# Recurrent heads of a two-layer block: sigmoid one pair ahead, outputs two by two, gate applied behind the output product

## What was changed

Step s now does on ACT the exponential of f and both halves of the sigmoid of pair s + 1, on PE the f products of pair s + 2 (one direction early in the step, one late), and product with sigma (kg) and query decay (qg) of pair s itself. Outputs come in two groups of two blocks per head. The v products are spread over steps -2 to 2, and the later adaLN slices run one step earlier. The loop runs from step -2 to step 21 instead of -1 to 24. The output weights are loaded by POOL in two casting DMAs during step 18, straight into their bf16 places; the multiplication by the gate on DVE is gone, and in the tail DVE multiplies the product by the gate out of PSUM, then adds x over the full 1024 columns. The x tiles and the staging buffers move to other places of the arena.

```diff
--- before.py
+++ after.py
@@ -569,7 +569,7 @@
 N_PAIRS = 20
-ADA_STEPS = tuple(range(3, 19))
+ADA_STEPS = tuple(range(2, 18))
 def pair_blocks(p):
@@ -593,23 +593,23 @@
 V_ORDER = (0, 1, 2, 3, 16, 17, 4, 5, 14, 15, 6, 7, 12, 13, 8, 9, 10, 11)
-V_STEP = (-1, -1, 0, 0, 0, 0, 1, 1, 1, 1, 1, 1, 2, 2, 2, 2, 2, 2)
+V_STEP = (-2, -2, -2, -1, -1, -1, -1, 0, 0, 0, 0, 1, 1, 1, 1, 2, 2, 2)
 HGRN_STEP = {
-    "pe": ("O", "X", "T", "A", "U0", "Y", "ada", "mods", "f_next", "U1", "v"),
-    "act": ("f", "O", "ln", "lf", "X", "T", "M", "Y", "ada", "mods", "E"),
-    "dve": ("mods", "U1_prev", "qg", "A", "scan", "U0", "fin", "v", "wo"),
-    "pool": ("load", "kg", "U1_prev", "fin_prev", "sub", "U0", "ada"),
+    "pe": ("T", "A", "O", "U0", "X", "ada", "mods", "f_ahead", "Y", "U1", "f_last", "v"),
+    "act": ("f", "ln", "T", "M", "O", "E", "exp", "ada", "mods", "X", "Y", "lf"),
+    "dve": ("mods", "scan", "A", "U0", "U1", "qg", "fin", "v"),
+    "pool": ("sub", "U0", "kg", "load", "ada", "U1", "fin"),
 }
...
     h, r = divmod(s - 6, 5)
-    if 0 <= h < 3 and r < 3:
-        return [(h, b) for b in ((2,), (1, 4), (3,))[r]]
-    if h == 3 and r < 2:
-        return [(3, b) for b in ((2, 3), (1, 4))[r]]
+    if 0 <= h < 3 and r < 2:
+        return [(h, b) for b in ((1, 4), (2, 3))[r]]
+    if s in (N_PAIRS, N_PAIRS + 1):
+        return [(3, b) for b in ((2, 3), (1, 4))[s - N_PAIRS]]
     return []
@@ -626,26 +626,19 @@
-    a1, a2 = s - 1, s - 2
-    if name in ("f", "ln", "lf", "scan", "M", "sub", "E"):
-        if 0 <= s < N_PAIRS:
-            yield name, s, 0
-    elif name == "f_next":
-        if 0 <= s + 1 < N_PAIRS:
-            yield "f", s + 1, 0
-    elif name in ("kg", "qg", "T", "A"):
-        if 0 <= a1 < N_PAIRS and (name not in ("qg", "A") or a1 % 5):
-            yield name, a1, 0
+    a = {"f": s + 1, "ln": s + 1, "exp": s + 1, "lf": s + 1, "f_ahead": s + 2, "f_last": s + 2,
+         "T": s - 1, "A": s - 1, "U0": s - 1, "U1": s - 1}.get(name, s)
+    if name in ("f", "ln", "exp", "lf", "scan", "M", "sub", "E", "kg", "qg", "T", "A"):
+        if 0 <= a < N_PAIRS and (name not in ("qg", "A") or a % 5):
+            yield name, a, 0
+    elif name in ("f_ahead", "f_last"):
+        if 0 <= a < N_PAIRS:
+            yield "f", a, 1 if name == "f_ahead" else 0
     elif name == "load":
-        if 0 <= s:
-            yield name, s, 0
-    elif name == "U0":
-        if 0 <= a1 < N_PAIRS:
-            yield "U", a1, pair_groups(a1 % 5)[0]
-    elif name in ("U1", "U1_prev"):
-        a = a1 if name == "U1" else a2
-        if 0 <= a < N_PAIRS and a % 5:
-            yield "U", a, pair_groups(a % 5)[1]
+        yield name, s, 0
+    elif name in ("U0", "U1"):
+        if 0 <= a < N_PAIRS and (name == "U0" or a % 5):
+            yield "U", a, pair_groups(a % 5)[int(name[1])]
     elif name == "v":
...
             if V_STEP[n] == s:
@@ -657,10 +650,6 @@
             yield "mods", 0, 0
-    elif name == "wo":
-        for c in range(8):
-            if s == N_PAIRS + c // 3:
-                yield "wo", c, 0
     elif name in ("X", "Y"):
...
         if n < len(outputs):
@@ -668,8 +657,8 @@
     else:
-        for h, b in outputs_of(s - 1 if name.endswith("_prev") else s):
-            yield name.replace("_prev", ""), h, b
+        for h, b in outputs_of(s):
+            yield name, h, b
 def hgrn_order(engine):
@@ -677,7 +666,7 @@
             yield "gate", n // 4, n % 4 + 1
-    for s in range(-1, N_PAIRS + 5):
+    for s in range(-2, N_PAIRS + 2):
         for name in HGRN_STEP[engine]:
@@ -789,14 +777,13 @@
         elif what == "f":
+            u = of["f", a, i]
+            t0, nt = block_tokens(pair_blocks(p)[i])
             w.wait_ge(s["wB%d" % (h % 2)], 16 * (h // 2 + 1))
-            for d in range(2):
-                u = of["f", a, d]
-                t0, nt = block_tokens(pair_blocks(p)[d])
-                w.wait_ge(s["free%d" % u.bank], u.before)
-                for c in range(8):
-                    mm = pe.matmul(k.bank(u.bank)[:, 0:nt], lhsT=k.wB[h % 2][:, 1 + d, c, :], rhs=k.hT[:, c, t0:t0 + nt], start=(c == 0), stop=(c == 7))
-                mm.then_inc(s["full%d" % u.bank], 1)
+            w.wait_ge(s["free%d" % u.bank], u.before)
+            for c in range(8):
+                mm = pe.matmul(k.bank(u.bank)[:, 0:nt], lhsT=k.wB[h % 2][:, 1 + i, c, :], rhs=k.hT[:, c, t0:t0 + nt], start=(c == 0), stop=(c == 7))
+            mm.then_inc(s["full%d" % u.bank], 1)
         elif what == "q":
...
             t0, nt = block_tokens(i)
@@ -887,7 +874,7 @@
     u, nt = of["f", a, d], 512 if a % 5 else 256
-    w.wait_ge(s["kg"], 2 * (a - 2) + d + 1)
+    w.wait_ge(s["kg"], 2 * (a - 1))
     w.wait_ge(s["full%d" % u.bank], u.full)
@@ -930,16 +917,17 @@
                 w.wait_ge(s["oneB"], 1)
-            for d in range(2):
+            for d in (1, 0):
                 act_sigma_exp(k, of, a, d)
         elif what == "ln":
-            for d in range(2):
+            for d in (1, 0):
                 sg = k.sig[par][d][:, 0:nt]
...
                 act.activation(out=sg, in_=sg, func=AF.Ln, bias=k.oneB[:, 0:1]).then_inc(s["sg_ln"], 1)
-            for d in range(2):
+        elif what == "exp":
+            for d in (1, 0):
                 sg = k.sig[par][d][:, 0:nt]
-                w.wait_ge(s["sg_ln"], 2 * a + d + 1)
+                w.wait_ge(s["sg_ln"], 2 * a + 2 - d)
                 act.activation(out=sg, in_=sg, func=AF.Exp, scale=-1.0).then_inc(s["sg"], 1)
...
             if a == 0:
@@ -947,7 +935,7 @@
             for d in range(2):
-                w.wait_ge(s["sg"], 2 * a + d + 1)
+                w.wait_ge(s["sg"], 2 * a + 2 - d)
                 act.activation(out=k.Hb[par][:, d, 1:1 + nt], in_=k.sig[par][d][:, 0:nt], func=AF.Ln, scale=k.lbv[:, 2, d, h:h + 1], bias=k.oneB[:, 0:1]).then_inc(s["lf"], 1)
...
             nch = nt // 64
@@ -1080,10 +1068,6 @@
             dve.scalar_tensor_tensor(out=o1, in0=k.bank(u.bank), scalar=k.hgT[:, 0:1], in1=k.ors[n % 2], op0=ALU.mult, op1=ALU.mult).then_inc(s["free%d" % u.bank], 1)
-        elif what == "wo":
-            w.wait_ge(s["gate_bc"], 16)
-            w.wait_ge(s["wos%d" % (a % 3)], 16 * (a // 3 + 1))
-            dve.tensor_tensor(out=k.o_wo[a], in0=k.o_stg[a % 3], in1=k.gate_bc[0], op=ALU.mult).then_inc(s["wo0"], 1)
 def pool_hgrn(k):
@@ -1095,13 +1079,18 @@
         if what == "load":
-            if p == 0 and 1 <= h < 3:
+            if a in (3, 8):
                 for d in range(2):
-                    u = of["f", a - 1, d]
+                    u = of["f", a + 1, d]
                     w.wait_ge(s["full%d" % u.bank], u.full)
-                load_wB(k, h + 1)
-            if a == N_PAIRS:
-                w.wait_ge(s["sg"], 2 * N_PAIRS)
+                load_wB(k, a // 5 + 2)
+            if a == N_PAIRS - 2:
+                for d in range(2):
+                    u = of["f", N_PAIRS - 1, d]
+                    w.wait_ge(s["full%d" % u.bank], u.full)
+                u = of["ada", len(ADA_STEPS) - 1, 0]
+                w.wait_ge(s["full%d" % u.bank], u.full)
+                load_wo0(k)
                 load_wC(k)
...
             w.wait_ge(s["mid"], a + 1)
@@ -1138,6 +1127,19 @@
+def load_wo0(k):
+    for lo, hi in ((0, 6), (6, 8)):
+        k.pool.dma_start(out=k.o_wos[lo // 6], in_=k.ewout_d[lo * 128:hi * 128, :].rearrange("(c p) n -> p c n", p=128)).then_inc(k.s["wo0"], 16)
...
 N_TILES = 16
@@ -1175,21 +1177,16 @@
     w.wait_ge(s["sg"], 2 * N_PAIRS)
-    for c in range(3):
-        sp.dma_start(out=k.o_stg[c], in_=k.ewout_d[c * 128:(c + 1) * 128, :]).then_inc(s["wos%d" % c], 16)
-    w.wait_ge(s["kg"], 2 * N_PAIRS)
     for t in range(2):
         sp.dma_start(out=k.o_xt[t], in_=k.x_d[t * 128:(t + 1) * 128, :]).then_inc(s["oxt%d" % t], 16)
+    w.wait_ge(s["kg"], 2 * N_PAIRS)
     w.wait_ge(s["Ep"], qg_done(N_PAIRS - 1))
...
     sp.dma_start(out=k.vgS, in_=k.vg_d.partition_broadcast(128)).then_inc(s["cconst"], 16)
-    for c in range(3, 8):
-        w.wait_ge(s["wo0"], c - 2)
-        sp.dma_start(out=k.o_stg[c % 3], in_=k.ewout_d[c * 128:(c + 1) * 128, :]).then_inc(s["wos%d" % (c % 3)], 16)
     w.wait_ge(s["fin"], 16)
-    sp.dma_start(out=k.gate_bc[1], in_=k.mods_d[0, 3 * D:4 * D].partition_broadcast(128)).then_inc(s["gate_bc"], 16)
+    sp.dma_start(out=k.gate_bc[1], in_=k.mods_d[0, 3 * D:4 * D].partition_broadcast(128)).then_inc(s["gate_bc1"], 16)
 def sp_tail(k):
@@ -1228,6 +1222,7 @@
     w.wait_ge(s["fin"], 16)
+    w.wait_ge(s["wo0"], 32)
     for t in range(N_TILES + 3):
...
             for n in range(2):
@@ -1328,12 +1321,16 @@
                 u = us.o[t][n]
-                w.wait_ge(s["oxt%d" % (t % 2)], 16 * (t // 2 + 1))
+                w.wait_ge(s["gate_bc"], 16)
                 if t >= 3:
...
                 w.wait_ge(s["full%d" % u.bank], u.full)
```

(42 more changed lines are left out.)

## What the kernel has to compute

```python
f = lb + (1 - lb) * sigmoid(f_raw);  k = 1 - f;  g = log(f)       # per direction
# scan over chunks of 64 tokens, state S (128 x 128) per head and direction
G = cumsum(g)                                                     # within the chunk
A[t, s] = sum_k q[t, k] k[s, k] exp(G[t, k] - G[s, k]),  s <= t
o = A v + (q exp(G)) S
S = exp(G_last) S + (k exp(G_last - G))^T v
# both directions are summed; the head's output is normalised and gated
y = concat([attn_out * silu(...), rms_norm(o_f + flip(o_b)) * silu(...)])
x_new = x + gate * (y @ w_out)                                    # gate: one row of 1024, from adaLN
```

## Baseline

| | value |
|---|---|
| Median time | 1226.88 us |
| Profiled execution: its time, span of its slowest core | 1219.78 us, 1218.6 us |
| Cores, shortest to longest span | 1209.4 to 1218.6 us |
| Mean granted TensorE clock of that core | 0.930 |
| PE busy | 1016.6 us (83%) |
| ACT busy | 664.6 us (55%) |
| DVE busy | 617.5 us (51%) |
| POOL busy | 465.2 us (38%) |

### Profiler output for the unedited kernel

One profiled execution on the slowest core, in us unless ns is written; L12 is line 12 of the kernel. 1 busy time (PEld: TensorE's weight loads), 2 busy tenths in 40 slices (PEclk: granted clock), 3 DMA queues, 4 the chain that ended last, 5 costly groups with the idle time before them and its releaser, 6 DMA issues.

```text
span 1218.6 us, 21657 instructions; the slowest of 8 cores (1209.4 to 1218.6 us)
## 1 busy us (share of the span) xinstructions
PE 1016.6 (83%) x7453; PEld 530.2 (44%) x7453; DVE 617.5 (51%) x1379; ACT 664.6 (55%) x967; POOL 465.2 (38%) x475
## 2 busy tenths in 40 slices
PE   1589998999999999998766667643599997899998
PEld 0245454556555655443433333322244443344443
DVE  3359885334433344136646556563456665255343
ACT  1156666999999997444566656651244443222200
POOL 2269994111111111113646547462355553122100
PEclk9799999999999999998878879776799998899999
DMA  9961210700010000200521514109733334320167
GB/s 204 164 144 52 70 35 2 122 2 2 2 16 1 2 1 2 34 1 1 77 37 19 79 18 53 19 18 233 213 108 104 104 105 121 70 69 19 70 208 275
DMA packets 44796, 87.63 MB, mean 72 GB/s; under 512 B 4848, under 2 KB 29584, under 8 KB 43536
## 3 DMA queue, kind: packets, MB, share of 16 engines
q0 software_dynamic: 26544, 29.36, 16.7%
q1 hardware_dynamic: 18144, 56.89, 14.5%
HBM read 98.81 MB, written 16.79 MB: 95 GB/s over the span
## 4 chain that ended last, share of the span: by engine, by line
PE 68%; DVE 9%; issue 7%; DMA 6%; ACT 6%; POOL 4%; another core or an unknown queue 0%; DVEq 0%; ACTq 0%; POOLq 0%; SPq 0%
PE psum L464 13%; PE psum L1429 9%; PE psum L428 7%; PE psum L1264 7%; PE psum L798 6%; PE psum L1438 5%; DMA arena<-ada_w 3%; PE psum L777 3%; DMA arena<-even_w_out 2%; PE psum L787 2%; PE psum L272 2%; PE psum L275 2%; PE psum L286 2%; PE psum L280 2%; DVE arena L1368 2%
## 5 line engine op out<-in xcount | busy, mean ns | idle before, releaser
L479 ACT ACTIVATE arena<-psum 128x1024 bf16<-128x1024 f32 x288 | 265.9, 1103 | 7.9 <-PE psum L464 7.9
L464 PE MATMUL psum<-arena 128*128 128x129 bf16 x2304 | 183.0, 221 | 8.2 <-DVE arena L499 6.0
L464 PEld LDWEIGHTS psum<-arena 128*128 128x128 bf16 x2304 | 130.8, 98 | 76.5 <-issue 61.5
L428 PE MATMUL psum<-arena 64*128 64x512 bf16 x576 | 112.1, 386 | 2.8 <-ACT arena L479 1.6
L1429 PE MATMUL psum<-arena 128*128 128x512 bf16 x512 | 112.8, 384 | 0.0
L1042 DVE SCALAR_TENSOR_TENSOR arena<-arena,psum 128x128 f32<-128x128 f32 x272 | 73.2, 340 | 54.9 <-PE psum L846 54.6
L552 POOL TENSOR_TENSOR arena<-arena 128x4 f32<-128x4 f32 x16 | 16.1, 1009 | 216.8 <-DVE arena L521 216.8
L798 PE MATMUL psum<-arena 128*128 128x512 bf16 (+1 forms) x320 | 87.0, 439 | 6.1 <-ACT arena L977 4.3
L1137 POOL TENSOR_TENSOR arena<-arena 128x512 bf16<-128x512 f32 x64 | 66.4, 1058 | 58.9 <-DVE arena L1042 58.9
L1264 PE MATMUL psum<-arena 128*128 128x512 bf16 x384 | 87.8, 386 | 0.0
L1429 PEld LDWEIGHTS psum<-arena 128*128 128x128 bf16 x512 | 50.7, 99 | 61.7 <-issue 2.7
(11 more groups left out here) (182 smaller groups left out, 1869.3 us busy)
## 6 DMA issues: line engine op xcount, KB each, us to landing
arena<-x SPq DMA_DIRECT2D x32, 512.0 KB, 4.9
out<-arena SPq DMA_DIRECT2D x32, 512.0 KB, 4.8
arena<-ada_w POOLq DMA_DIRECT2D x16, 512.0 KB, 6.9
arena<-out SPq DMA_DIRECT2D x16, 512.0 KB, 5.7
arena<-ada_w POOLq DMA_DIRECT2D x4, 1024.0 KB, 31.1
arena<-even_w_A POOLq DMA_DIRECT2D x4, 1024.0 KB, 57.3
arena<-even_w_out SPq DMA_DIRECT2D x8, 512.0 KB, 14.6
arena<-odd_w_D POOLq DMA_DIRECT2D x4, 1024.0 KB, 11.3
```

The source lines that it names most:

```text
L428: mm = pe.matmul(k.bank(3 + 2 * (g % 2) + m), lhsT=k.qkT[rows, 4 + b // 4, j * 128:(j + 1) * 128], rhs=k.qkT[rows, b // 4, q0:q0 + 512], s ...
L464: mm = pe.matmul(acc_of(k, m, t)[:, 0:129], lhsT=k.Et[g % 3][:, m * 512 + t * 128:m * 512 + (t + 1) * 128], rhs=k.vaug[:, j, b // 4, 0:129 ...
L479: e = act.activation(out=k.Et[g % 3], in_=k.psum[:, 3 + 2 * (g % 2):5 + 2 * (g % 2), :].rearrange("p b n -> p (b n)"), func=AF.Exp)
```

## Timing with the edit

The edit cost 0.66% of the run time.

The changed kernel takes 1234.44 us (median of 9 runs, 1229.27 the lowest) against 1226.88 us before (9 runs); the ratio is 1.0066, 95% interval 1.0048 to 1.0084. It is slower by two thirds of a per cent. The forecast was 1168 us.

A forecast was written before the change was run, and what follows sets the result against it. The prediction saw no full engine but a chain around the engines bounding the recurrent steps. From 1227 us it took 33 for three heads, 5 for the first and 23 at the stage's end, added 2: 1168 us, range 1142 to 1192.

The forecast's parts named there:

- A step falls from 15.0 to 12.8 us: Recurrent steps: with the next sigmoid and later f products made a step early, three heads were to lose 33 us.
- 5 us off the first head: First recurrent head: a smaller gain of 5 us was claimed, because the v products fill PE there.
- 23 us off the end of the stage: Recurrent stage's end: 29.8 us waiting for output weights goes, some 7 us of output work comes out; 23 us less.
- 2 us more in the tail: Tail: DVE's extra 1024-column operation per tile was to fit beside PE's work; 2 us charged for the start.
- The sum: Whole kernel: 1227 less 33, 5 and 23, plus 2, was to give 1168 us.
- The strongest way to slower, near 1235 us,: Recurrent steps growing to 16 us on ACT's T copy; weight loads in one queue delaying the tail 20 us; slower: 0.04.

## Looking back

### Why the prediction was wrong

The change moves the sigmoid one pair and the f products two pairs ahead, groups the outputs, takes the output weights without a multiplication and applies the gate behind the product. It was forecast at 1168 us (1142 to 1192) and measured at 1234.44 us against 1226.88, ratio 1.0066 (1.0048 to 1.0084).

The main cause of the outcome is a wait that the new order itself makes in the recurrent steps: the f product for two pairs ahead shares a PSUM bank with a slice of the later adaLN product, and ACT copies that slice only behind the decays and the second exponential. Moving this one product and its copy ahead of the decays, with all else of the change in place, gave 1203.55 us, ratio 0.9836 (0.9809 to 0.9862): 28 us. The second cause is DVE's added operation in the tail: the new tail is 21 us longer, as much as the end of the recurrent stage gained, and with that operation cut to 64 of its 1024 columns 14 of these 21 us came back. Of the 66 us between forecast and measurement the wait is thus 28, the tail 19 and the stage's end 3; the remaining 16 or so lie in the recurrent steps and were not traced to a cause.

- *A step falls from 15.0 to 12.8 us, since the f products leave the chain: 33 us off three heads.* Wrong, and the largest error; the 12.8 us had also been estimated without a sum of the loop that remains. In the changed kernel's trace a head lasted 75.3 us, as before, on core 3, at a granted clock of 0.77 where before had 0.84; with only the v products put back, which left the time as it was, the second head took 72.1 us on half of the cores and 76.5 us on the others, and the three heads together gained 10 us. The argument that f products leave the chain looked at the data they feed and not at where they stand in PE's fixed order and on whose bank they wait: PE waited 14.5 us per head for a 0.15 us copy, and the sum of squares, the second state product and, by ACT's order, the decay logarithm stood behind it. With state product and decay logarithm put ahead of the waiting products instead, the heads shrank to about 69 us as well, but the kernel only to 1221.56 us (ratio 0.9984): PE still waited 15 us for the copy over the last three heads. With the adaLN slice's product and copy early the step is 13.6 us (67.3 and 68.7 us a head), so even without this wait 12.8 us was too low.
- *5 us off the first head.* Wrong in sign. The first scan starts 11.6 us later, and the second head's first scan 15.3 us later (612.3 for 597.1 us, core 3). With the v products back in their old steps the first scan came 5 to 8 us earlier and the first head took 8 to 11 us longer; the time stayed at 1232.28 us (ratio 1.0066): the place of these products is not the cause. With the slice early, the second head's first scan is at 599.5 to 605.7 us over the cores, 5 us later than before on average, so some 10 of the 15 us go with the same wait.
- *23 us off the end of the stage, since the weights come earlier and without a multiplication.* Right in mechanism and nearly in size: last scan to first output product went from 54.3 to 34.3 us. No weight transfer is waited for any more.
- *2 us more in the tail, since DVE is busy 108 of 193 us and 16 times 1.2 us fits.* Wrong by 19 us. The second part of the change alone (weights loaded early without a multiplication, gate applied in the tail), on the old recurrent order, took 1226.41 us (ratio 1.0022, 1.0006 to 1.0038): its stage end was 20 us shorter and its tail 21 us longer (198.6 for 177.4 us). With the add cut to 64 columns the operation went from 1.23 to 0.23 us, the tile from 11.25 to 10.26 us, the kernel to 0.9882 of before (0.9836 to 0.9928). DVE, ACT and POOL answer each other once per tile in a loop (add, square, power, scaling, sum, power, normalisation) that was already as long as PE's 9.9 us: PE waited 0.23 us per tile for it before. The free third of DVE's time (it was busy for 80.5 of 120 us in the repeating part) was wait time inside this loop and not room. The Trainium skill, Perfetto Trace Analysis, section Identifying the Most-Contended Engine, takes the engine with the highest occupancy as the one to improve first (and judges TensorE by FLOPs reached and weight loads instead). In this tail the share of busy time did not tell: with the added operation DVE is busy 64% of the stretch (125.8 of 198 us), PE 80%, its weight loads 39%, and the microsecond that came off DVE's operation came off the tile. The same page, section Optimization Strategy, has one look from the gaps to the semaphore that ends them; that finds it, as PE's wait on the v normalisation went from 0.23 to 1.56 us per tile.
- *The sum.* With the measured sizes: 1227, less 20 at the end, plus 21 in the tail, plus about 5 in the recurrent steps (ratio 1.0066 for the whole, 1.0022 for the second part alone; the trace with the v products put back has its last scan 8 us later than before), is 1233 us. Without both causes the kernel took 0.9693 of before, 1189 us at the first chip's time, within the forecast range; this kernel leaves x out of 960 columns.
- *The strongest way to slower, near 1235 us,* was to be ACT's copy of the transposed product (T) waiting for POOL, and weights in one queue holding up the tail. Neither came: that copy waited 9.6 us for its transposes in 240 us of core 3, and the tail's first product waited for POOL's last gated output (4.0 us there), not for a transfer. Nor did a step grow to 16 us: it stayed near 15 us on average. That 1235 us is the measured time is coincidence; what came was PE's wait for another copy of ACT, and a longer tail in place of a late one.

The Trainium skill, PSUM — Partial Sum Buffer, section PSUM bank collisions raise a hardware error, has PSUM guarded per bank and quadrant of partitions, or simply per bank, and not by address; by that rule a copy of two columns over all partitions holds the whole bank from the next writer. This kernel's semaphores are set so, and the trace agrees: the f product starts 0.1 us behind the end of the copy. No run here shows what an unguarded access would do; they show the price of the guard, 2.04 us in one step of the changed kernel and up to 6.6 us in another.

4.3 us of the tail's 21 lie ahead of the first v normalisation. Core 0's traces divide them: the added operation stands in that stretch twice (2.4 us), and PE does the transposes and output products of the third tile in 1.9 us more, at a granted clock of 0.81 over the stretch where before had 0.92; no transfer is waited for there. Why the clock is lower there is open. Open too are the remaining 13.6 us of a step and the first scan's delay, beyond that the v products' place doesn't change the time.

### What to carry over

When work is moved ahead in a kernel with fixed order per engine, ask of the moved product not only what it feeds but what frees its buffer, at which place of the other engine's list that stands, and what now queues behind it; a tiny copy late in a list can hold a whole step. Idle time of an engine is room only if it is not a wait inside a loop that the engine itself closes: before adding 1.2 us per tile to an engine that is busy for 67%, look whether the engine that bounds the stretch already waits a little for it in every tile. Moving a product with its evacuation, as one, was worth 28 us here, and cost two words in two lists.

### What was not expected of the hardware

The granted clock didn't reward fewer PE gaps in the recurrent heads. With the slice early a head took 67 us with PE busy for 49.2 us at a granted clock of 0.82; before, 75 us with 50.1 us at 0.84. The steps are denser and still fall to half clock (1.2 GHz) in part of the f products. With the wait still there (the v products put back) core 0's second head took 72.1 us with PE busy for 45.3 us at 0.88. In the tail, the same PE work of 159 us ran at 0.96 to 0.98 in both rhythms.
